# Gates of the next tile made earlier and in four pieces in an mLSTM mixer

### What does this kernel compute?

```python
q, k, v, o, i_pre, f_pre = split_last(x @ w_in, MLSTM_SIZES)   # 512, 512, 1024, 1024, 8, 8
ig = soft_cap((i_pre + b_i).astype(f32))                        # 15 * tanh(x / 15)
lf = jax.nn.log_sigmoid(soft_cap((f_pre + b_f).astype(f32)))
...
def step(carry, inp):
    c, n, m = carry
    qc, kc, vc, ic, fc = inp
    b = jnp.cumsum(fc, axis=-1)
    d = jnp.where(causal, b[..., :, None] - b[..., None, :] + ic[..., None, :], -jnp.inf)
    g = b + m[..., None]
    mt = jnp.maximum(g, d.max(-1))
    w_inter = jnp.exp(g - mt)
    att = jnp.exp(d - mt[..., None]) * jnp.einsum('bhtd,bhjd->bhtj', qc, kc)
    num = w_inter[..., None] * jnp.einsum('bhvd,bhtd->bhtv', c, qc) + jnp.einsum('bhtj,bhjv->bhtv', att, vc)
    den = w_inter * jnp.einsum('bhd,bhtd->bht', n, qc) + att.sum(-1)
    h = num / jnp.maximum(jnp.abs(den), jnp.exp(-mt))[..., None]
    ...
...
h = rms_norm(h, mh_norm)
out = (h * jax.nn.sigmoid(o)) @ w_out        # then x = LayerNorm(ALPHA * x + out)
```

### What was edited?

ScalarE's `gates(t + 1)` stands before the copies of pieces 4 to 6 instead of after them. VectorE's `gates` is cut in four functions, called at four places of its order for a tile. The instructions are the same.

```diff
@@ -2966,9 +2966,9 @@
                     if t:
                         norm_root(t - 1)
                     if ahead:
+                        gates(t + 1)
                         for c in range(4, NOC):
                             keep("p", NOC * (t + 1) + c)
-                        gates(t + 1)
                     if t:
                         norm_scale(t - 1)
                     act.wait_ge(ms_ok, t + 1)
@@ -2995,13 +2995,19 @@
                 def chunk_ready(t, last):
                     dve.wait_ge(fill_kept["a"], FILL_COUNT[FILL_AT["p", NOC * t + last]])
 
-                def gates(t):
+                def gate_sums(t):
                     chunk_ready(t, 0)
                     tt(g16s[:, :], row(t)[:, INO - 2 * H:INO], bias[:, :], ALU.add).then_inc(pre, 1)
+
+                def gate_caps(t):
                     dve.wait_ge(cap, t + 1)
                     tsc(g16s[:, :], g16b[:, :], CAP, None, ALU.mult).then_inc(cap2, 1)
+
+                def gate_odds(t):
                     dve.wait_ge(em, 2 * t + 1)
                     tsc(lfs[:, :], lfs[:, :], 1.0, None, ALU.add).then_inc(em, 1)
+
+                def gate_logs(t):
                     dve.wait_ge(ln, t + 1)
                     if t < SAMP:
                         tsc(lfs[:, :], lfs[:, :], -1.0, None, ALU.mult).then_inc(lf_ok, 1)
@@ -3057,7 +3063,10 @@
                     keep_x(n)
                     if n == 1:
                         dve.wait_ge(here, 16 * 5)
-                        gates(0)
+                        gate_sums(0)
+                        gate_caps(0)
+                        gate_odds(0)
+                        gate_logs(0)
                 begin(0)
                 for t in range(TILES):
                     one, ahead = t < SAMP, t + 1 < TILES
@@ -3090,6 +3099,8 @@
                     ins.then_inc(att, 1)
                     if t:
                         residual(t - 1)
+                    if ahead:
+                        gate_sums(t + 1)
                     if not one:
                         tt(dsel[:, :, :], mid(ex[:, 3, :], NB), last(C["newest"], H), ALU.mult).then_inc(dsel_ok, 1)
                         dve.wait_ge(att_tk, 3 * (t + 1))
@@ -3120,6 +3131,8 @@
                         d4 = den[:, :, :].rearrange("p a (q g) -> p a q g", g=2)
                         wide = [(d4[:, 0, a:b, g], d4[:, 2, a:b, g], e4[:, a:b, g, :], bank[:, SNUM[g][i], 0:(b - a) * VA]) for g in range(2) for i, (a, b) in enumerate(((0, 3), (3, 4)))]
                     wide = [(d, r, o, src.rearrange("p (h x) -> p h x", x=VA)) for d, r, o, src in wide]
+                    if ahead:
+                        gate_caps(t + 1)
                     for d, r, o, src in wide:
                         ins = V.tensor_copy(d.unsqueeze(2), src[:, :, DV:VA])
                     ch(ins)
@@ -3133,11 +3146,13 @@
                     dve.wait_ge(num_kept, t + 1)
                     if one and t:
                         norm_factors(t - 1)
+                    if ahead:
+                        gate_odds(t + 1)
                     ch(tt(attT[:, :, :], Em[:, :, :], Em[:, :, :], ALU.mult))
                     ch(V.tensor_reduce(ms[:, 0, :], attT[:, :, :], AX, ALU.add))
                     tsc(ms[:, 1, :], ms[:, 0, :], 1.0 / DV, 1e-6, ALU.mult, ALU.add).then_inc(ms_ok, 1)
                     if ahead:
-                        gates(t + 1)
+                        gate_logs(t + 1)
                     if t:
                         norm_end(t - 1)
                     dve.wait_ge(root, t + 1)
```

### What does the profiler show before the change?

One profiled execution on the slowest core, in us unless ns is written; L12 is line 12 of the kernel. 1 busy time (PEld: TensorE's weight loads), 2 busy tenths in 40 slices (PEclk: granted clock), 3 DMA queues, 4 the chain that ended last, 5 costly groups with the idle time before them and its releaser, 6 DMA issues. The chain is left out here.

```text
span 4178.3 us, 49839 instructions
## 1 busy us (share of the span) xinstructions
PE 3721.6 (89%) x17208; PEld 2797.4 (67%) x17208; DVE 2485.0 (59%) x5436; ACT 991.8 (24%) x2784; POOL 1494.8 (36%) x1332
## 2 busy tenths in 40 slices
PE   9788976778899979989999889968999799899998
PEld 4477863445777767767777645547777677677776
DVE  0155543332698898875555513365998888755556
ACT  0123202222222255531110012221222455411000
POOL 0021114331033565565554200000345655555552
PEclk9889787888999989999999999988999899899999
DMA  3100038895488999999999674424788999999996
GB/s 135 44 12 21 27 106 234 236 257 170 163 321 297 352 400 417 416 403 386 390 388 396 253 261 171 161 75 163 281 325 338 386 416 417 400 399 387 397 402 249
DMA packets 366355, 1154.18 MB, mean 276 GB/s; under 512 B 33666, under 2 KB 157203, under 8 KB 338138
## 3 DMA queue, kind: packets, MB, share of 16 engines
q0 software_dynamic: 159920, 570.80, 35.7%
q1 hardware_dynamic: 180394, 511.00, 33.5%
q10 hardware_dynamic: 25792, 69.21, 4.4%
HBM read 1084.85 MB, written 61.52 MB: 274 GB/s over the span
## 5 line engine op out<-in xcount | busy, mean ns | idle before, releaser
L2112 POOL DMA_INDIRECT peer_ru<-in_u_rows,peer_expert x512 | 761.6, 1487 | 1561.3 <-DVE peer_dot L2430 763.1
L2196 PE MATMUL peer_bank<-peer_xT,peer_u 128*128 128x288 f32 x4096 | 1033.0, 410 | 1.5 <-ACT held L2325 1.5
L2196 PEld LDWEIGHTS peer_bank<-peer_xT,peer_u 128*128 128x128 f32 x4096 | 776.3, 192 | 207.9 <-issue 2.7
L2430 DVE CUSTOM_DVE_ANT_0 peer_ru<-peer_ru,x 128x1024 f32<-128x1024 f32 x512 | 625.2, 1221 | 455.8 <-PE peer_bank L2251 420.0
L2420 DVE SCALAR_TENSOR_TENSOR y<-peer_rv,peer_weight,y 128x1024 f32<-128x1024 f32 x512 | 657.5, 1284 | 98.4 <-issue 57.0
L2120 POOL DMA_INDIRECT peer_rv<-in_v_rows,peer_expert x512 | 524.0, 1023 | 237.7 <-issue 142.7
L2251 PE MATMUL peer_bank<-peer_u 128*128 128x288 f32 x1408 | 362.1, 420 | 36.1 <-DMA peer_u<-in_v 36.1
L2273 ACT ACTIVATE peer_act_g<-peer_dot 128x1 f32<-128x1 f32 x512 | 103.3, 202 | 1101.9 <-DVE peer_dot L2430 1093.1
L2251 PEld LDWEIGHTS peer_bank<-peer_u 128*128 128x128 f32 x1408 | 276.9, 197 | 119.3 <-DMA peer_u<-in_v 40.6
L2251 PE MATMUL peer_bank<-region 128*128 128x288 f32 x1408 | 345.0, 406 | 0.0
L2251 PEld LDWEIGHTS peer_bank<-region 128*128 128x128 f32 x1408 | 267.5, 190 | 73.9
(11 more groups left out here) (527 smaller groups left out, 4764.7 us busy)
## 6 DMA issues: line engine op xcount, KB each, us to landing
peer_u<-in_uT SPq DMA_DIRECT2D x128, 1024.0 KB, 8.7
peer_u<-in_v SPq DMA_DIRECT2D x32, 2048.0 KB, 11.8
region<-in_v SPq DMA_DIRECT2D x32, 2048.0 KB, 12.6
held<-in_w_in_o SPq DMA_DIRECT2D x30, 1792.0 KB, 7.3
mla_vals<-in_cache_ckv POOLq DMA_DIRECT2D x256, 128.0 KB, 4.9
held<-in_wq SPq DMA_DIRECT2D x16, 2048.0 KB, 8.6
mla_keys<-in_keysT SPq DMA_DIRECT2D x176, 144.0 KB, 5.4
scratch_early<-peer_hidden ACTq DMA_DIRECT2D x44, 576.0 KB, 9.7
```

Source lines behind the costliest of these rows:

```text
L2112: pool.indirect_dma_start(ru[:, n % U_ROWS, :], None, u_rows, bass.IndirectOffsetOnAxis(ap=expert[:, T, k:k + 1], axis=0)).then_inc(ru_in[ ...
L2196: mm = mmul(bank[:, UNIT_BANKS[i], 0:TD], u[:, h % URING, i % 2, k, :], xT[:, k, :], start=k == 0, stop=k == KD - 1)
L2430: V.tensor_tensor_reduce(r, r, x[:, T, :], 1.0, 0.0, ALU.mult, ALU.add, dot[:, n:n + 1]).then_inc(dot_ok, 1)
```

### What were the times without the change?

| | before |
|---|---|
| median of 3 runs | 4183.1 us |
| lowest and highest run | 4163.33 and 4185.18 us |
| span of the profiled execution | 4178.3 us |
| TensorE matmul busy | 3721.6 us (89%) |
| VectorE busy | 2485.0 us (59%) |
| ScalarE busy | 991.8 us (24%) |
| projection matmuls of the mixer (560) | 223.5 us, from 2396.1 to 2737.3 us |

### What happened to the run time?

Change in run time: -0.5%.

The changed kernel takes 4149.12 us, median of 20 runs (4125.95 to 4161.48); the kernel before takes 4164.24 us over 20 runs (4153.28 to 4185.18), of which the three given ahead of the prediction were the first. The ratio is 0.995, 95% interval 0.9937 to 0.9964: 0.4 to 0.6% faster, or 15 to 26 us of 4164.

What follows compares the result with a forecast made beforehand. The prediction took TensorE to set the pace where the change acts. Savings of 6.3, 4.4, 4.0 and 3.4 us at four changes of tile, together 18 us from 4183, gave 4165 us, range 4151 to 4179.

Steps and rivals of the forecast that it cites:

- The starting point: The time of the kernel before from which the saving of 18 us was taken: 4183 us.
- The four terms of the sum: Savings forecast at the four changes of tile, in order: 6.3, 4.4, 4.0 and 3.4 us, together 18 us.
- TensorE waits for the log forget gates, and the wait goes: At the end of a tile TensorE stands 3.98 us for VectorE's log forget gate; with gates earlier, products follow at once.
- The clock falls in the wait and costs 1.4 us in the next piece and about 1 us in the small products: After the wait, the 400-column piece takes 6.92 us against 5.54 us without one; small products between lose part of a microsecond each.
- ScalarE has room for the gates before the three copies: ScalarE idles 6.40 us before the first copy, so the gates fit; the copy is a few tenths late at worst.
- the chain of last copy, scaling and end of the LayerNorm of the tile before, mix and diagonals caps the gain: At later changes of tile, scaling can start 3.4 us earlier, plus 1 us of slack: at most 4.4 us gained each.
- The third change: Third change of tile, the second with norm work in its chain: a saving of 4.0 us.
- The cap: Most that a later change of tile can gain: 3.4 + 1.0 = 4.4 us, with the diagonals' spreading product at about 1.9 us.
- The slower outcome, copies held up by the gates until TensorE waits for a bank,: ScalarE, waiting for VectorE inside the gates, delays the copies: 3 us for each of four tiles, 4195 us; chance of slower 0.05.
- The peer stages stay as they are: The peer stages were forecast not to change; no saving or loss was counted there.

### Why the time came out below the range although the mechanism held

The main cause of the measured gain is that TensorE no longer stands for 3.98 to 4.60 us at each of the four changes of tile, waiting for gates that ScalarE made only after its last copy. The four changes together are 16.7 us shorter: 6.25, 4.30, 2.53 and 3.64 us. The last three gain less, because a wait for VectorE's mix (the tile that the output projection reads) takes the place of a part of it: 1.91 us at the second and the third, and 7.29 instead of 4.83 us at the fourth. With only ScalarE's order changed the kernel took 4149.43 us, as with the whole change (4149.12 us), against 4164.83 us for the kernel before run beside it; with only VectorE's gates cut in four it took 4182.65 us.

- **The starting point.** The prediction took 18 us from 4183, the median of three runs, and came to 4165 us with a range down to 4151, 1.9 us above what was measured. This is the step that failed: over 20 runs the kernel before has a median of 4164.24 us, 19 us lower, and two of the three first runs were its two slowest of 20. The three already lay 22 us apart, more than the whole saving. The saving itself was forecast at 18 us. By the medians it is 15.1 us, by the ratio 20.8 us (15 to 26), by the trace of the mixer 17.7 us. From 4164 the same sum gives 4146 us.
- **That 18 meets 17.7 is in part luck.** The four terms of the sum gave 16.7 us, with the third 1.5 us short. The other 1.0 us came from shorter waits for weights and a piece after one of them, which the sum did not have and which no run ties to the change.
- **TensorE waits for the log forget gates, and the wait goes.** Right. All four waits, 3.98, 4.32, 4.33 and 4.60 us, are gone.
- **The clock falls in the wait and costs 1.4 us in the next piece and about 1 us in the small products.** Right at the first change: filling the wait with useless products left the gates as late as before and still took 2.4 us off it, with the piece at 5.54 instead of 6.92 us. At the second and third change the same products won only 0.8 and 0.3 us and at the fourth nothing, because TensorE then waited longer for the mix. The Trainium skill, page "TensorE: Matmul & The Clock Gate", Part 1, describes a gate between 2.4 and 1.2 GHz that follows how busy the array has been. The granted clock of 0.50 after the idle wait and of 1.00 after the filled one agrees.
- **ScalarE has room for the gates before the three copies.** Right: the first copy is 0.16 us late. Even 4.5 us late, with VectorE's gates uncut, it delayed nothing, because the last piece waits longer for its weights. The prediction gave no view on whether the cut was needed; it was not, and alone it costs 13.7 us in the four changes of tile.
- **At the later changes the chain of last copy, scaling and end of the LayerNorm of the tile before, mix and diagonals caps the gain.** Right. The terms were 6.3, 4.4, 4.0 and 3.4 us; measured were 6.25, 4.30, 2.53 and 3.64 us. With ScalarE's norm scaling also ahead of the copies the second and third change fell to the 15.98 us of the first, and the fourth by 2.0 us.
- **The third change was put at 4.0 us and gave 2.53.** The cap was computed with the product that spreads the diagonals at 1.9 us; there it took 3.25 us, as the clock fell once more after the new wait of 1.91 us for the mix. With that wait removed it took 1.98 us.
- **The slower outcome, copies held up by the gates until TensorE waits for a bank,** did not come. It needed a copy about 7 us late (an estimate): before the change the first copy started 7.41 us ahead of the piece that needs its bank, and takes 0.53 us.
- **The peer stages stay as they are.** No gain or loss there is tied to the change, but unchanged code moves by more than the gain. The mixer's first Gram products (of q and k) started at 2454.81 us in the kernel before and at 2428.89 us in the kernel with ScalarE's part alone, with the same program ahead of them. Of these 25.9 us, 13.6 us arise in one stretch of the first layer, far from any edit, which takes 325.95 us in the one and 312.33 us in the other. There TensorE's clock differs between like pieces of work, as the last section shows. That this also set the three first runs of the kernel before apart from the later ones is not shown.

### What carries over to other kernels?

When one engine waits for a short exchange between two others, look for work of fixed order that stands ahead of it and does not feed it; here three copies stood ahead of three tiny activations, and one engine's order was enough to move. Cutting VectorE's work in pieces brought nothing that could be told here: with and without the cut the four changes of tile differ by 0.2 us. In front of a partner that answers late the same cut dragged real work behind the wait and cost 13.7 us. Price a wait of TensorE with the slower products after it (2.4 us after a wait of 3.98 us here), but ask whether another wait stands right behind them. Take the level of a small gain's forecast from as many runs as the gain needs, or forecast the difference alone.

### What did the hardware show that was not expected?

A wait of TensorE of 1.91 us had no effect on the products after it at the second change of tile (spread 1.99 us, granted clock 1.00) and was followed by a clock of 0.50 at the third (3.25 us), in the same kernel; with ScalarE's part alone it came out the same, 1.98 us and 3.33 us. In the changed kernel the clock was still at 1.00 during the wait at the third change, and fell after the next products had begun. What decides between the two was not isolated.

The clock also differs between like pieces of work far from the change. The first layer runs the same 440 matmuls for chunk after chunk; these are two chunks in a row in the kernel before (columns as in the windows of the mixer: stretch, length, busy time and count, granted clock, DMA share, GB/s):

```profile
289.13:359.12 69.99, 62.21 (x440) 0.93 0.05 18
359.12:436.09 76.97, 68.53 (x440) 0.87 0.04 16
```

VectorE is busy for 42.5 us in both. In the kernel with ScalarE's part alone the order is reversed: 76.95 us and then 70.01 us. Over 18 such chunks in six traces, those with a granted clock of 0.93 or more took 67.3 to 70.0 us, and those at 0.87 or less 74.0 to 77.9 us. What makes the clock fall in one chunk and not in the other was not isolated.
